# Hybrid pooling and RG-LRU step on 8 cores: loads ahead of the role branch, and the final norm's inputs made on TensorE

## The chip, the cores and the metric

One Trainium2 chip, all 8 NeuronCores, one launch. The metric is the device time in microseconds (us) of the slowest core; everything is in float32. Cores 0 to 6 run the *long* role, core 7 runs the *short* role. Both roles stand in one program, and each engine branches to its role at the start.

## The reference

One layer of a decoder trunk on 512 prompt tokens and 8 sequences of 8 new tokens, width 2048:

```
proj = x @ w_in            -> u_a (1024), gate_a (1024), u_b, gate_b, m_a, m_b (2048 each)
y_a  = ((windowed means of u_a - u_a) @ pool_w, per group) * pool_scale * silu(gate_a)
xc   = causal conv (4 taps) of u_b;  r, i = sigmoid(16 blocks of 128x128 on xc + bias)
a    = exp(-8 r softplus(-L));  b = sqrt(1-a^2) * i * xc;  h = scan(a, b);  y_b = h * silu(gate_b)
merged = sigmoid(m_a+b0) * (y_a @ w_proj_a) + sigmoid(m_b+b1) * (y_b @ w_proj_b)
out  = merged @ w_out
y    = layernorm(2**0.25 * x + out) * ln_g + ln_b
```

It also returns the last rows of u_a and u_b and the last h of each sequence.

## The kernel before, in words

**Work and roles.** Every core makes 64 prompt tokens of its own; the weights, some 120 MB, are streamed whole by each core. The recurrence needs all tokens before its own, so a long core computes `u_b` and the recurrence for 512 tokens (its 448 earlier ones and its 64), channel tile by channel tile (16 tiles of 128 channels), and everything else for its 64 tokens alone. The short core makes the first 64 prompt tokens and all 64 new ones: 128 tokens, no history.

**Stream.** All weights come as blocks of 512 KB (128 partitions x 1024 floats) through SP's queue into places of `raw` (4 places for `u_b` weights; 16 others on a long core, 14 on the short one), and at the end also into `tail_raw`. `Plan` writes out by hand the order of TensorE's steps (`steps`) and the order of blocks (`blocks`); per block it knows the place and the block that was there before, and `sync_program` (L539) waits for `block_used` of that one before it issues the load. The kinds are `u_b` (two blocks a tile), `x` (long core: 8 blocks with x of all 512 tokens) and `row` (weights of a row product for the own tokens: `u_a`, `gate_a`, `gate_b`, `m_a`, `m_b`, `proj_a`, `proj_b`, and at the end `out` on the short core, `pair` on a long one). `u_b` on long cores is made of three fp32r products of high and low parts (L611 to L613), for which ScalarE (L770) and VectorE (L928) split every `u_b` and `x` block. Row products on long cores have 64 tokens as the stationary side, so two of them stand side by side in the upper and lower half of a bank (L674). On the short core `u_b` is L600, and rows are split (L661 to L663) up to `m_b`.

**Head.** In `build`, SP loads `role_sb` and one block, the first of `u_b` (L1350), and then branches by role. After the branch a long core issues x blocks 0, 1, 2 (L552), three small loads (L554 to L556), x block 3, the second `u_b` block (L558), and the other x blocks. The short core issues `x_own` in four parts of 256 KB (L532), then the second `u_b` block, then rows. Its x stands in a buffer of its own.

**End of a long core.** The steps after the last `u_b` tile are: six rows of `proj_b`, `gates` of tile 15, the eight other rows of `proj_b` part 0, then `PROJ_B_LAST` (the last two blocks of each of 4 panels, in the order of `pair_last`: panel 0 block 6, panel 1 block 6, panel 0 block 7, ...), with transposes of the merged rows (`turn`, L737), and 32 `pair` blocks: `pair` q multiplies the merged rows by two panels of `w_out` into one bank (first panel in partitions 0 to 63, second in 64 to 127). `pair` 0 and 1 each take 16 blocks and end in a bank each. When a pair is complete VectorE makes z = 2**0.25 * x + bank (L1071) and its `bn_stats` (L1072). x in this layout comes by a load of POOL's queue, `x_rows` (L1287). After both: `bn_aggr` (L1183), one product with `fold` on TensorE (L750) that joins the two halves' moments, a few small steps, and two `scalar_tensor_tensor` a pair (L1196: (z - mean) * gamma; L1197: * rstd + beta), then the store. gamma and beta come as rows broadcast to 64 partitions twice, four loads of 256 KB in `norm_load` (L1248): gamma when `proj_b` panel 0's part 0 ends, beta and `fold` when panel 0's part 1 ends. gamma lies over `bias`, beta and `fold` in the region that `x_s` had.

## Time and profile before

| | us |
|---|---|
| median of 3 runs | 457.75 |
| the profiled execution, device time | 457.95 |
| its span on the slowest core (core 3, long) | 456.1 |
| its span on core 7 (short) | 455.6 |
| spans of the other long cores | 450.9 to 455.4 |

The device time of the profiled execution is 1.85 us over the span of its slowest core. Durations and moments below are from that execution; moments are us from the first instruction of the core named. "Pieces of the chain" are the work that ended last, followed back. In a timeline, the square bracket says how long the engine sat idle before and what ended it. A float32 product of 512 columns shows as two MATMUL records; MATMUL durations overlap, so the step from one start to the next is the real price.

### The profile page before, as it was taken

The numbers are of one execution on the slowest core, as the hardware profiler recorded it, in microseconds if no ns is written. First come the engines' busy times: TensorE is split into PE (matmuls) and PEld (weight loads), VectorE is DVE, ScalarE is ACT, GpSimd is POOL, SyncE is SP. The second block draws the span as 40 slices with busy tenths as digits, with TensorE's granted clock in tenths as the row PEclk, the third lists the DMA queues.
The fourth block names the chain that finished last, engine by engine and source line by source line (L and its number), as shares of the span: only waits on it lengthen the run. The fifth ranks groups of instructions, "written<-read, shape, count | busy, mean of one in ns | idle before, by whom it ended". The sixth has DMA issues, their size and how long they took to land.

```text
span 456.1 us, 5247 instructions; the slowest of 8 cores (450.9 to 456.1 us)
## 1 busy us (share of the span) xinstructions
PE 422.5 (93%) x1862; PEld 235.5 (52%) x1862; DVE 243.4 (53%) x363; ACT 180.6 (40%) x241; POOL 32.7 (7%) x69
## 2 busy tenths in 40 slices
PE   6689999999999999999999999999999998699960
PEld 2447465385747475656564747474838383123210
DVE  2547645545374747473748474747464845652113
ACT  3433362343544461516553626364444444320000
POOL 1220101010000000010101010100000100110000
PEclk9898999999999999999999999999999999979995
DMA  6999999997999999889998999999999899999942
GB/s 193 329 341 343 306 347 322 329 319 215 294 304 322 306 283 300 286 284 306 341 336 298 308 298 299 330 332 305 338 284 341 263 349 325 346 306 336 331 187 52
DMA packets 40259, 137.26 MB, mean 301 GB/s; under 512 B 4835, under 2 KB 7043, under 8 KB 40098
## 3 DMA queue, kind: packets, MB, share of 16 engines
q1 hardware_dynamic: 36946, 131.56, 88.7%
q10 hardware_dynamic: 2688, 3.56, 2.4%
q0 software_dynamic: 592, 1.73, 1.4%
q8 instruction: 17, 0.28, 0.3%
q14 instruction: 16, 0.13, 0.1%
HBM read 136.21 MB, written 0.62 MB: 300 GB/s over the span
## 4 chain that ended last, share of the span: by engine, by line
PE 81%; DMA 8%; DVE 4%; SPq 2%; ACT 2%; issue 2%; DVEq 0%; ACTq 0%
PE ps L674 34%; PE ps L611 13%; PE ps L613 12%; PE ps L612 12%; DMA sb_all_raw<-ub_w 4%; DMA sb_long_tail_raw<-row_w 4%; PE ps L623 2%; PE ps L625 2%; PE ps L624 2%; PE ps L686 2%; SPq L552 1%; PE ps L737 1%; PE ps L697 1%; DVE sb_long_val L1102 1%; SPq L560 1%
## 5 line engine op out<-in xcount | busy, mean ns | idle before, releaser
L674 PE MATMUL ps<-sb_all_raw,sb_long_x_own 128*64 128x512 f32 x512 | 115.0, 596 | 0.0
L611 PE MATMUL ps<-sb_long_x_s,sb_long_hi 128*128 128x512 f32 x256 | 104.3, 408 | 9.2 <-DVE sb_long_x_s L928 6.4
L613 PE MATMUL ps<-sb_long_x_s,sb_long_lo 128*128 128x512 f32 x256 | 102.6, 401 | 0.0
L612 PE MATMUL ps<-sb_long_x_s,sb_long_hi 128*128 128x512 f32 x256 | 102.4, 400 | 0.0
L674 PEld LDWEIGHTS ps<-sb_all_raw,sb_long_x_own 128*64 128x64 f32 x512 | 36.7, 137 | 68.3 <-issue 67.8
L611 PEld LDWEIGHTS ps<-sb_long_x_s,sb_long_hi 128*128 128x128 f32 x256 | 48.9, 191 | 34.2 <-issue 8.9
L613 PEld LDWEIGHTS ps<-sb_long_x_s,sb_long_lo 128*128 128x128 f32 x256 | 48.8, 191 | 11.8
L612 PEld LDWEIGHTS ps<-sb_long_x_s,sb_long_hi 128*128 128x128 f32 x256 | 48.9, 191 | 11.1
L928 DVE TENSOR_TENSOR sb_long_lo<-sb_all_raw,sb_long_hi 128x1024 fp32r<-128x1024 f32 x32 | 39.1, 1222 | 24.1 <-ACT sb_long_hi L770 24.1
L993 DVE SCALAR_TENSOR_TENSOR sb_long_gx<-sb_long_i_tanh,sb_long_conv_x 128x512 f32<-128x512 f32 x16 | 11.1, 693 | 56.3 <-ACT sb_long_i_tanh L812 56.3
L770 ACT ACTIVATE sb_long_hi<-sb_all_raw 128x1024 fp32r<-128x1024 f32 x32 | 33.4, 1046 | 9.6 <-DMA sb_all_raw<-ub_w 4.9
L977 DVE SCALAR_TENSOR_TENSOR sb_long_conv_x<-sb_long_conv_ext,sb_long_params,sb_long_conv_x 128x512 f32<-128x512 f32 x48 | 35.9, 748 | 1.4
L1215 POOL TENSOR_TENSOR sb_long_small_lo<-sb_long_small_raw,sb_long_small_hi 128x256 fp32r<-128x256 f32 x16 | 14.7, 920 | 281.2 <-ACT sb_long_small_hi L786 281.2
L811 ACT ACTIVATE sb_long_r_tanh<-ps,sb_long_bias_ri 128x512 f32<-128x512 f32 x16 | 11.0, 690 | 57.5 <-PE ps L625 52.9
L794 ACT ACTIVATE sb_long_conv_ext<-ps 128x512 f32<-128x512 f32 x16 | 9.6, 599 | 53.1 <-PE ps L613 48.6
L804 ACT ACTIVATE sb_long_conv_x_hi<-sb_long_conv_x 128x512 fp32r<-128x512 f32 x16 | 10.1, 630 | 50.4 <-DVE sb_long_conv_x L977 50.4
L674 PE MATMUL ps<-sb_all_raw,sb_long_yb_s 128*64 128x512 f32 x104 | 24.0, 613 | 4.3 <-DVE sb_long_val L1102 4.3
L836 ACT ACTIVATE sb_long_low<-ps 64x512 f32<-64x512 f32 x18 | 10.7, 594 | 33.2 <-PE ps L674 32.7
L1102 DVE TENSOR_TENSOR sb_long_val<-ps,sb_long_low 64x512 f32<-64x512 f32 x18 | 12.2, 680 | 20.8 <-ACT sb_long_low L836 20.7
L1004 DVE SCALAR_TENSOR_TENSOR sb_long_root<-sb_long_decay,sb_long_root 128x512 f32<-128x512 f32 x16 | 11.1, 693 | 18.9 <-ACT sb_long_root L824 18.8
L824 ACT ACT_TABLE_LOAD x16 | 20.5, 1283 | 0.3
L1033 DVE TENSOR_TENSOR_SCAN sb_long_root<-sb_long_decay,sb_long_gx 128x512 f32<-128x512 f32 x16 | 19.6, 1224 | 0.5
(111 smaller groups left out, 407.4 us busy)
## 6 DMA issues: line engine op xcount, KB each, us to landing
sb_all_raw<-row_w SPq DMA_DIRECT2D x190, 512.0 KB, 13.3
sb_all_raw<-ub_w SPq DMA_DIRECT2D x32, 512.0 KB, 11.3
sb_long_tail_raw<-row_w SPq DMA_DIRECT2D x18, 512.0 KB, 18.2
sb_all_raw<-long_x SPq DMA_DIRECT2D x8, 512.0 KB, 10.8
sb_long_small_raw<-lru_w ACTq DMA_DIRECT2D x15, 128.0 KB, 6.5
sb_long_pool_w<-pool_w ACTq DMA_DIRECT2D x1, 1024.0 KB, 14.7
sb_long_bias<-b_merge SPq DMA_DIRECT2D x8, 128.0 KB, 7.6
sb_long_silu_a<-long_x_rows POOLq DMA_DIRECT2D x1, 512.0 KB, 6.2
```

The lines of the kernel that those rows point to most:

```text
L611: pe.matmul(out, hi, b.x_s[:, k, 0:r.u], start=k == 0, stop=False)
L612: pe.matmul(out, hi, b.x_s[:, k, r.u:], start=False, stop=False)
L613: ins = pe.matmul(out, lo, b.x_s[:, k, 0:r.u], start=False, stop=k == DT - 1)
L674: ins = pe.matmul(out, x, w, start=begin, stop=end)
L770: act.activation(dst, src, ACT.Copy).then_inc(s.hi_ready, 1)
L824: act.activation(b.root[:, :], b.half[:, :], ACT.Sqrt, scale=0.25).then_inc(s.root_ready, 1)
L928: dve.tensor_tensor(dst, src, f32(hi), ALU.subtract).then_inc(s.dve_lo, 1)
L977: ins = dve.scalar_tensor_tensor(out=b.conv_x[:, :], in0=b.conv_ext[:, k:k + X], scalar=col(CONV_W + k * DT), in1=b.conv_x[:, :], op0=ALU. ...
L993: dve.scalar_tensor_tensor(out=b.gx[:, :], in0=b.i_tanh[:, :], scalar=1.0, in1=b.conv_x[:, :], op0=ALU.add, op1=ALU.mult).then_inc(s.gated, 1)
L1033: dve.tensor_tensor_scan(b.root[:, :], b.decay[:, :], b.gx[:, :], 0.0, ALU.mult, ALU.add).then_inc(s.h_ready, 1)
L1102: dve.tensor_tensor(b.val[0:tok, u % 2, :], src, b.low[0:tok, :], ALU.add).then_inc(s.row_val, 1)
L1215: pool.tensor_tensor(b.small_lo[:, :], b.small_raw[:, :], f32(b.small_hi[:, :]), ALU.subtract).then_inc(s.small_lo, 1)
```

## The change

1. **Head.** Four blocks instead of one are issued ahead of the branch: first `u_b` block, two blocks `x_head` (new input), second `u_b` block. On a long core the two are x blocks 0 and 1, and the order of blocks is now `u_b` 0, x 0, x 1, `u_b` 1, x 2, ...; they take the last two places of `raw` (`HEAD_PLACE`), where the ring of other blocks now starts. On the short core they are all of `x_own` (two loads of 512 KB with 4 KB a partition), which now lies in those two places, not used by its ring; its four loads after the branch are gone.
2. **gamma and beta on long cores.** `norm_load` goes. One load of 32 KB from ScalarE's queue (in the head, behind `pool_w`) brings 8 rows: the four 512-column pieces of `ln_g` and of `ln_b`, and beside them 0/1 columns that select one row for 64 partitions. A new step `norm` on TensorE, ahead of `proj_b` panel 0 block 6, multiplies them in 4 products of 8 partitions into the banks that `u_b` and the gates had. ScalarE copies gamma to SBUF at its program's end (2 copies of 512 columns); beta stays in PSUM.
3. **Residual on long cores.** `x_rows` and its 512 KB load go. `fold` grows to 128 KB: its second half is 2**0.25 times the identity. In the first block of each `pair`, TensorE waits for `fold` and adds 8 products (x on chip as the stationary side, 128 columns each) into the bank. L1071 goes; `bn_stats` and the norm's first step read the pair's bank in PSUM.

The short core's end stays as it is.

```diff
@@ Plan
+                if n == 0 and t == 0:
+                    self.block(("u_b", 0, 0))
+                    for part in range(HEAD_X if r.older else 0):
+                        self.block(("x", part))
+                    self.block(("u_b", 0, 1))
+                elif n and t % (UB_TICKS // UB_PARTS) == 0:
                     self.block(("u_b", n, t * UB_PARTS // UB_TICKS))
...
+            if self.r.halves and self.units[u] == PROJ_B_LAST[0] and h == PROJ_B[1][0]:
+                self.step(("norm",))
...
+        if self.r.older:
+            rows = rows[-HEAD_X:] + rows[:-HEAD_X]
@@ sync_program
-        if j < FIRST_STREAMED:
+        if j < UB_PARTS + (HEAD_X if r.older else 0):
             continue
-        if not r.older and block == ("u_b", 0, 1):
-            for part in range(OWN_PARTS):
-                x_own(part)
@@ tensor_program
+        if kind == "pair" and h == 0:
+            pe.wait_ge(s.fold_landed, 16)
+            for c in range(4):
+                for a in range(2):
+                    k = (2 * p + a) * PANEL // P + c
+                    ins = pe.matmul(bank[OWN * a:OWN * (a + 1), c * P:(c + 1) * P], b.x_own[:, k, r.look:], b.fold[:, P:], start=False, stop=False)
...
+    def norm():
+        pe.wait_ge(s.norm_landed, 16)
+        pe.wait_ge(s.ub_copied, DT)
+        pe.wait_ge(s.i_ready, DT)
+        for i, bank in enumerate(BANK_GAMMA + BANK_BETA):
+            ins = pe.matmul(ps[:, bank, :], b.bias[0:NORM_ROWS, 1, i * P:(i + 1) * P], b.bias[0:NORM_ROWS, 0, :], start=True, stop=True)
+        ins.then_inc(s.norm_spread, 1)
@@ scalar_program
+            if r.halves:
+                act.dma_start(b.bias[0:NORM_ROWS, :, :].rearrange("p a n -> p (a n)"), io[r.name + "_norm"]).then_inc(s.norm_landed, 16)
...
+    if r.halves:
+        act.wait_ge(s.norm_spread, 1)
+        for q, bank in enumerate(BANK_GAMMA):
+            act.activation(b.gamma[:, q * PANEL:(q + 1) * PANEL], ps[:, bank, :], ACT.Copy).then_inc(s.gamma_ready, 1)
@@ vector_program
         if kind == "pair":
-            z = b.z[:, p * PANEL:(p + 1) * PANEL]
             dve.wait_ge(s.block_used, plan.done[j])
-            dve.wait_ge(s.rows_landed, 16)
-            then(dve.scalar_tensor_tensor(out=z, in0=z, scalar=ALPHA, in1=ps[:, BANK_ROW[u % 2], :], op0=ALU.mult, op1=ALU.add), s.out_step)
-            mark(dve.bn_stats(b.stats[:, p, :], z), s.z_stats)
+            mark(dve.bn_stats(b.stats[:, p, :], ps[:, BANK_ROW[u % 2], :]), s.z_stats)
...
-            then(dve.scalar_tensor_tensor(out=z, in0=z, scalar=b.shift[:, 0:1], in1=b.gamma[:, cols], op0=ALU.subtract, op1=ALU.mult), s.rest_step)
-            dve.scalar_tensor_tensor(out=z, in0=z, scalar=b.rstd[:, 0:1], in1=b.beta[:, cols], op0=ALU.mult, op1=ALU.add).then_inc(s.normed, 1)
+            bank = BANK_ROW[plan.at["unit", "pair", q, 0] % 2]
+            then(dve.scalar_tensor_tensor(out=z, in0=ps[:, bank, :], scalar=b.shift[:, 0:1], in1=b.gamma[:, cols], op0=ALU.subtract, op1=ALU.mult), s.rest_step)
+            dve.scalar_tensor_tensor(out=z, in0=z, scalar=b.rstd[:, 0:1], in1=ps[:, BANK_BETA[q], :], op0=ALU.mult, op1=ALU.add).then_inc(s.normed, 1)
@@ pool_program
-                pool.dma_start(b.z[:, :], io[r.name + "_x_rows"]).then_inc(s.rows_landed, 16)
...
-                norm_load(b.gamma, 0)
...
                 pool.dma_start(b.fold[:, :], io[r.name + "_fold"]).then_inc(s.fold_landed, 16)
-                norm_load(b.beta, 1)
@@ build
-            for j in range(FIRST_STREAMED):
-                place = plans[0].raw[j]
-                sp.dma_start(raw[:, place, :], io["ub_w"][j]).then_inc(landed[place], 16)
+            sp.dma_start(raw[:, 0, :], io["ub_w"][0]).then_inc(landed[0], 16)
+            for i in range(HEAD_X):
+                sp.dma_start(raw[:, HEAD_PLACE + i, :], io["x_head"][i]).then_inc(landed[HEAD_PLACE + i], 16)
+            sp.dma_start(raw[:, 1, :], io["ub_w"][1]).then_inc(landed[1], 16)
```

## Rows read from the trace of the kernel before

**Rows 1.** Spans and granted clock of the cores.
```profile
core 3: 456.1 us, clock 0.973
...
core 7: 455.6 us, clock 0.964
```
**Rows 2.** Stretches of core 3: PE, PEld, DVE, ACT, POOL busy (count), PEclk, DMA share, GB/s.
```profile
0.00:10.00 10.00, 7.03 (x12) 2.84 (x12) 1.94 (x5) 3.60 (x4) 0.52 (x5) 1.00 0.66 189
10.00:20.00 10.00, 7.33 (x24) 5.52 (x24) 5.76 (x5) 4.24 (x4) 1.49 (x3) 0.83 0.99 314
...
200.00:250.00 50.00, 50.00 (x224) 28.06 (x222) 30.74 (x43) 22.78 (x31) 3.32 (x7) 1.00 0.93 307
...
400.00:410.00 10.00, 9.29 (x38) 2.67 (x36) 4.89 (x8) 3.12 (x6) 0.45 (x1) 0.79 1.01 297
...
420.00:430.00 10.00, 10.00 (x48) 3.12 (x44) 0.00 (x0) 0.00 (x0) 0.00 (x0) 1.00 0.99 327
```
**Rows 3.** Chain that ended last on core 3, in order of time: two DMA pieces.
```profile
13.48 18.21 DMA sb_all_raw<-ub_w
...
424.94 17.25 DMA sb_long_tail_raw<-row_w
```
**Rows 4.** Timeline of core 3, SP's issues in the head: start, us.
```profile
1.14 0.38 SPq L1350 DMA_DIRECT2D sb_all_raw<-ub_w  x1
2.93 1.28 SPq L552 DMA_DIRECT2D sb_all_raw<-long_x  x3
...
7.26 0.67 SPq L558 DMA_DIRECT2D sb_all_raw<-ub_w  x1
```
**Rows 5.** Chain of core 7, its head.
```profile
2.87 4.63 issue
7.50 0.35 SPq L532
```
**Rows 6.** Stretches of core 7, same columns as rows 2.
```profile
0.00:10.00 10.00, 7.97 (x12) 3.14 (x12) 0.55 (x2) 1.49 (x2) 2.05 (x8) 1.00 0.28 73
10.00:20.00 10.00, 3.82 (x16) 3.29 (x16) 1.39 (x2) 1.26 (x2) 0.47 (x1) 0.67 0.93 201
```
**Rows 7.** DMA issues of core 3: KB each, median us from issue to landing.
```profile
sb_long_bias<-long_norm POOLq DMA_DIRECT2D x2, 256.0 KB, 8.8
...
sb_long_fold<-long_fold POOLq DMA_DIRECT2D x1, 64.0 KB, 6.8
```
**Rows 8.** Timeline of POOL's queue on core 3.
```profile
200.07 0.60 POOL L1287 DMA_DIRECT2D sb_long_silu_a<-long_x_rows  x1 [0.39 <-issue]
...
357.51 1.06 POOL L1248 DMA_DIRECT2D sb_long_bias<-long_norm  x2 [2.04 <-DVE sb_long_val L1096]
...
397.72 0.59 POOL L1293 DMA_DIRECT2D sb_long_fold<-long_fold  x1
```
**Rows 9.** Timeline of PE on core 3, its end.
```profile
386.06 7.95 PE L674 MATMUL ps<-sb_all_raw,sb_long_yb_s 128*64 128x512 f32 x36
398.33 1.98 PE L674 MATMUL ps<-sb_all_raw,sb_long_yb_s 128*64 128x512 f32 x4 [4.33 <-DVE sb_long_val L1102]
...
415.50 14.89 PE L674 MATMUL ps<-sb_all_raw,sb_long_m_s 128*64 128x512 f32 x68
...
441.06 1.08 PE L674 MATMUL ps<-sb_long_tail_raw,sb_long_m_s 128*64 128x512 f32 x4 [0.18 <-DMA sb_long_tail_raw<-row_w]
442.33 1.08 PE L674 MATMUL ps<-sb_long_tail_raw,sb_long_m_s 128*64 128x512 f32 x4 [0.19 <-DMA sb_long_tail_raw<-row_w]
```
**Rows 10.** Timeline of DVE on core 3, the end.
```profile
443.45 0.69 DVE L1071 SCALAR_TENSOR_TENSOR sb_long_silu_a<-sb_long_silu_a,ps 128x512 f32<-128x512 f32 x1 [10.31 <-PE ps L674]
444.17 0.69 DVE L1072 BATCH_NORM_STATS2 sb_long_stats<-sb_long_silu_a 128x6 f32<-128x512 f32 x1
```
**Rows 11.** Chain of core 7: products of 128 columns, and its end.
```profile
345.32 1.78 PE ps L600 x16
...
394.83 48.08 PE ps L674 x112
```

More of the change, by code:

```diff
@@ L53 @@
 UB_RAW, UB_HI, AHEAD = 4, 2, 6
+HEAD_X = 2
 USE, LAG, EDGE_LAG, LAST_LAG = 3, 10, 8, 4
@@ L281, in ranks @@
             latest[raw[j]] = j
-        self.raw, self.raw_before, streamed, self.raw_count = raw, before, {}, {}
+        streamed = {} if self.r.older else {HEAD_PLACE + i: 1 for i in range(HEAD_X)}
+        self.raw, self.raw_before, self.raw_count = raw, before, {}
         for j in range(n):
@@ L380 @@
 ROLES = (LONG, SHORT)
+HEAD_PLACE = max(r.ring for r in ROLES) - HEAD_X
 def inputs_of(r):
-    s = {"x_rows": (P, PW) if r.halves else (r.tok, D),
-         "keep": (P, r.starts), "mean": (P, 2 * GROUPS, r.tok) if r.halves else (r.xo, GROUPS, r.tok)}
-    if not r.older:
-        s |= {"x_own": (P, DT, r.xo)}
-    else:
-        s |= {"x": (X_PARTS, P, X_K * r.u)}
+    s = {"keep": (P, r.starts), "mean": (P, 2 * GROUPS, r.tok) if r.halves else (r.xo, GROUPS, r.tok)}
+    if r.older:
+        s |= {"x": (X_PARTS - HEAD_X, P, X_K * r.u)}
     if r.halves:
-        s |= {"norm": (2, 2, 1, PW), "fold": (P, P)}
+        s |= {"norm": (NORM_ROWS, 2 * PANEL), "fold": (P, 2 * P)}
+    if not r.halves:
+        s |= {"x_rows": (r.tok, D)}
     if r.samples:
@@ L455, in allocate @@
            [("x_s", [P, DT, 2 * (r.xo if r.raw_ub else r.u)], F32R)],
-           [("tail_raw", [P, r.tail_raw, HALF]), ("m_s", [P, DT, r.tok]), *([("beta", [P, PW]), ("fold", [P, P]), ("off", [P, 1])] if r.halves else [("z", [P, D])]),
+           [("tail_raw", [P, r.tail_raw, HALF]), ("m_s", [P, DT, r.tok]), *([("gamma", [P, PW]), ("fold", [P, 2 * P]), ("off", [P, 1])] if r.halves else [("z", [P, D])]),
             ("stats", [P, PANELS, 6]), ("moments", [P, 2]), ("var", [P, 1]), ("dev", [P, 1]), ("rstd", [P, 1]), ("shift", [P, 1])])
@@ L738, in turn @@
         ins.then_inc(s.turn_done, 1)
-    do = {"u_b": u_b, "gates": gates, "row": row, "look": look, "mix": mix, "turn": turn}
+    do = {"u_b": u_b, "gates": gates, "row": row, "look": look, "norm": norm, "mix": mix, "turn": turn}
     for i, (what, *which) in enumerate(plan.steps):
@@ L1451 @@
             mean[r.look + np.arange(r.tok), g, np.arange(r.tok)] -= 1
-        rows = stream[r.hist:]
         if r.halves:
```

65 lines of the change are left out of this document (30 added, 35 removed).

## The prediction

> **What bounds the kernel now.** I read the spans of all cores first. Two kinds of core end almost together: long core 3 at 456.1 us and the short core 7 at 455.6 [rows 1]. A change to one role alone can therefore win next to nothing, so each role needs its own sum, and the time is that of the later one.
>
> On a long core I read the stretches next. In its middle TensorE is busy all the time while the DMA share is 0.93 (stretch 200:250) [rows 2]: TensorE sets the pace and the stream has a little slack. The chain of waits then shows the two places where a transfer decides. The first is a `u_b` block issued at 13.48 that lands 18.21 us later [rows 3]: the head is a queue of blocks, and from its end at 31.7 TensorE's chain runs to about 377. The second is the last `w_out` block, issued at 424.94 and landed 17.25 us later [rows 3]. In the timeline of PE's end, 68 records go through in 14.89 us, 0.22 a record, 0.88 us a block of four; the last blocks follow each other at 442.33 - 441.06 = 1.27 us, each ended by its DMA [rows 9]. So from about 430 the queue, full since some 360, decides. After the last block come 12 us of steps on VectorE and of stores.
>
> On the short core the head is worse. SP takes the branch at 2.87 and issues nothing for 4.63 us, until 7.50 [rows 5]; core 3 issues at 2.93 [rows 4]. The short core moves 73 GB/s in the first 10 us and 201 in the next ten [rows 6], core 3 189 and 314 [rows 2].
>
> **Part 1, the head, long core.** x 0 is issued at 2.93 today [rows 4]. Ahead of the branch it would follow the first block by one issue, 1.14 + 0.38 = 1.52: 1.4 us earlier. x 1 gains the same; the second `u_b` block moves from 7.26 to about 2.4. Moved past it in SP's queue are three small loads and x 2, x 3: SP reaches the branch about three issues (1.3 us) later but has three fewer (3.31 - 2.93, twice, and 0.67, together about 1.4) behind it, so x 2 and the small loads go out up to 0.8 later, and from x 4 on all go out about 0.7 earlier. The four blocks give the queue 2 MB, over 6 us of work at 327 GB/s (stretch 420:430) [rows 2], so those later issues starve nothing. The gain is that of the queue's start, 1.4 at most, and 0.7 (SP's own gain) if the queue is not full before. I take 1.2, nearer to the row of x 0 since the share is 0.99 from 10 us on [rows 2]. From 31.7 the chain is TensorE's, which shifts as a whole; the extra issue on ScalarE (about 0.5 us for the 32 KB of `norm`) stands ahead of tile 0's copy, while PE's next wait is on the `u_b` block behind, so it costs nothing; uncovered it would cost 0.5.
>
> **Part 1, short core.** By 20 us core 3 has moved (189 + 314) x 10 us = 5.0 MB and core 7 (73 + 201) x 10 us = 2.7 MB [rows 2, 6]. If four blocks are in the queue before the branch, the 2 MB last until about 9, and SP is back at 7.50: the idle time vanishes, and x comes in 4 KB pieces instead of 2 KB. 2.3 MB at 327 GB/s is 7.0 us; if only the issues gain (7.50 to 12.1 is spent on four x loads), it is 4.6 less whatever the branch costs more. I take 6, with 3 to 8 as ends. The short core's stream is full from 20 to 300, then TensorE sets its end with 112 records in 48.08 us [rows 11], with no load in the way; both shift. Core 7: 455.6 - 6 = 449.6. It is then no longer the slowest.
>
> The stall after the branch is a fetch of instructions by the look of it: the short role stands second in the program. The Trainium skill (Runtime: NRT & Kernel Launch, Instruction fetch mechanics) says the same: a taken branch outside the loaded pages has to fetch its target by DMA first. That speaks against this change, as 2 MB of weights would be in the engines ahead of that fetch; the page DMA: Bandwidth & Descriptors (Queues, rings and completion order) says an engine takes its queues in turn, by which the fetch would not wait for them. By the first alone the branch costs more than 4.63, by both about the same; no row of before shows a fetch with a full queue behind a branch.
>
> **Part 2, gamma and beta.** Removed: four loads of 256 KB, the first pair issued at 357.5, the other just behind `fold` at about 398 [rows 7, 8], both in the stretch in which the queue is full to the end. 1 MB is two blocks, at the last blocks' pace 2 x 1.27 = 2.5 us [rows 9]; at the 297 GB/s of the stretch 400:410 [rows 2] 3.5. `fold` grows by 64 KB, 0.2 us. The queue's end moves by 2.3 to 3.3 us; I take 2.3, since the last landings go at that pace. The other end is nothing, if TensorE takes over (below).
>
> Added on PE: four products of 8 partitions, 512 columns, full 128 outputs. The nearest row is the short core's float32 product of that shape: 48.08 / 112 = 0.43 a record, two a product [rows 11], 3.4 us in all; half of that if it ran like the half-width ones, 1.7. Where: after the eight rows behind `gates`, ahead of panel 0 block 6. In the row of 36 records this is the ninth block; then PE waits 4.33 us for VectorE's value of the last part-0 panel [rows 9]. The products' own waits (the last tanh of the gates, the last `u_b` copy, a load of the head) are over by then. So 3.4 us fall into a hole of 4.33 and cost nothing; queued behind them are panel 0 block 6, which then ends about 0.9 before the hole does, and the ring place that it frees, which a queue 17 us deep doesn't miss. Without the hole they would cost 3.4. They also fill it: today the granted clock falls from 2.4 to 1.2 GHz behind the hole. Its mean in 400:410 is 0.79 [rows 2], that is 4.2 us at the lower level with 2.1 us of work lost, and the first four records after the hole take 1.98 us where four take 1.08 later on [rows 9], partly before 400. PE may save up to 2.8 us there. ScalarE's two copies of gamma stand where it has nothing else to do.
>
> **Part 3, the residual.** The removed 512 KB are issued at 200 [rows 8], where PE sets the pace [rows 2]: no gain. Added on PE, twice: 8 products of 128 columns. Like the short core's 16 records of 128 columns, 1.78 us each time [rows 11]; if the two halves run beside each other as in L674, 0.9. Together 1.8 to 3.6 us of PE. PE's own end without DMA waits would be: about 10 blocks were left at 428.4, 428.4 + 10 x 0.88 = 437.2, against 443.4 in fact, so 6.2 us of PE are covered by the queue. New: 437.2 - 1.2 (head) - 2.8 to 0 (clock) + 1.8 to 3.6 = 435.0 to 439.6. The queue's end gives 443.4 - 1.2 - 2.3 = 439.9. The queue still decides, barely. `fold` is issued at 397.7 and lands in 6.8 [rows 7, 8], so at about 404 with the head's gain; PE wants it at about 405 at the earliest (409.2 today, less 1.2 and 2.8). A miss stalls PE alone, within its cover.
>
> At the very end L1071 goes: 444.17 - 443.45 = 0.7 us [rows 10]. `bn_stats` then reads PSUM; L1071 with one PSUM operand takes the 0.69 that L1072 takes without [rows 10], so I add nothing; were each of the five operations that now read PSUM 0.1 slower, the gain would be 0.2.
>
> The Trainium skill (VectorE: DVE Perf Modes, The TRN2 errata) gives PSUM sources 62 cycles of 0.96 GHz more than SBUF ones. By it the five operations cost an estimated 0.3 us more and the 0.7 shrinks to 0.4; the two equal rows above don't show it, for one of two operands.
>
> **The sum.** Core 3: 456.1 - 1.2 - 2.3 - 0.7 = 451.9; with the 1.85 us around the span 453.75. The profiled execution stands 0.2 over the median, so 453.5, against 457.75: 0.9% faster. Cores 1 and 5 end within a microsecond of core 3 today and have the same sum. A measurement of this kernel tells about 2% (9 us) from no change, so I expect "within".
>
> **Rivals.**
> (a) *The short core keeps the end.* Its branch costs 3 to 4 us more behind the queued blocks. Then its gain is 2 to 3 us: span 453, time 455. For: today the engines are nearly idle during the 4.63 us, then they would be full. Against: the queue has work until 9, so the first 1.5 us of delay are covered. The Trainium skill's rule on branches (Runtime: NRT & Kernel Launch, Instruction fetch mechanics) is the reason to fear it; no row here prices it.
> (b) *PE takes over the tail, with no gain from the removed loads.* The hole keeps its clock loss and the residual runs at 3.6: end of PE at 439.6 to 440.5, and with less head gain span 453, time 455. For: cover and added work are nearly equal. Against: 0.9 us of hole is little to lose the clock on.
> (c) *Slower than before.* PE's added products are not covered: they come at 1.2 GHz (6.9 us instead of 3.4) and behind the hole instead of in it, and the residual costs 3.6: 437.2 - 1.2 + 6.9 + 3.6 = 446.5 against 443.4, less the 0.7: span 458.5, time 460. It decides from the point where added PE work on the path passes 8 us (443.4 + 0.7 - 437.2 + 1.2). Against: the products' inputs are all ready when the hole opens.
> (d) *The gain is larger:* both loads' megabyte is worth 3.3 us and the head 1.5, PE keeps up: 456.1 - 1.5 - 3.3 - 0.7 = 450.6, time 452 or below, if the loads hold up the slowest DMA engine more than their bytes say.
> (e) *The head doesn't do what it says on a long core:* the queue's rate alone limits it, so that it gains SP's 0.7 and no more: 454.
>
> **How the numbers follow.** The forecast 453.5, with (e) in its own spread, 0.62; (a) 0.12; (b) 0.12; (d) 0.10; (c) 0.04. The range takes in (a), (b), most of (d) and the unknowns of each term: 450.5 to 457.0. Faster by over 2% needs 448.6, beyond every term's end together (1.5 + 3.5 + 0.7 = 5.7 us on core 3) and also more than 6 from the short core: 0.04. Slower by over 2% needs 466.9, beyond (c) but for two such things at once: 0.03. Within: 0.93.
>
> **What would show it.** Head, long: the first x load at about 1.5, the deciding `u_b` block landed at about 30.5. Short: SP's first issue after the branch at 7.5 to 9 and the first 20 us over 4.5 MB; its span under 451. Tail: 8 records of the new products of about 0.43 inside the old hole, no 4 us wait there, clock near 1 in 400:410; the last block landed near 438.5, still waited for by PE. End: no L1071, `bn_stats` at 0.7 right after the last product. Wrong I would be if the short core is still within a microsecond of the slowest, if PE's last blocks don't wait for DMA (then the price was PE's), or if the last block lands less than 2 us earlier than the head's shift explains.

## The result, and the profile after it

The changed kernel takes 453.08 us (median of 4 runs), the kernel before took 458.12 beside it; the ratio is 0.9885 [0.9856, 0.9914]. One of the four runs behind 458.12 took 513.26 us, in a slower state of the chip that the ratio leaves out. The forecast was 453.5 with 450.5 to 457.0, "within 2%". So the time came out, 0.4 us off. How it came about is another matter: of the three terms of the sum, one was too large, one too small, the clock that was to come back did not, and what ends last on a long core was in this execution mostly no longer what the forecast named.

The spans of the cores in the profiled execution (453.09 us):

```profile
core 3: 450.1 us, clock 0.976
...
core 5: 451.3 us, clock 0.982
...
core 7: 448.2 us, clock 0.968
```

Core 3 stood at 456.1 and core 7 at 455.6 [rows 1]. Core 5 now ends last; a forecast of 451.9 was made for the long cores.

**The short core's head.** The chain of core 7, its start:

```profile
4.09 8.15 issue
12.24 0.35 SPq L569
```

The stall of 4.63 us behind the branch [rows 5] has become 8.15. Its stretches, in the columns of rows 6:

```profile
0.00:10.00 10.00, 7.87 (x12) 3.14 (x12) 0.48 (x1) 1.49 (x2) 0.20 (x4) 1.00 0.73 184
10.00:20.00 10.00, 3.81 (x32) 3.65 (x32) 2.76 (x6) 3.25 (x5) 2.32 (x4) 1.00 0.78 202
```

The first ten microseconds move 184 GB/s instead of 73, as four blocks are queued, but the next ten stay at 202 against 201 [rows 6]: the queue runs dry before SP is back. 3.9 MB by 20 us, where the forecast wanted over 4.5.

**The long core's head.** Stretches of core 3, in the columns of rows 2:

```profile
0.00:10.00 10.00, 7.07 (x12) 2.84 (x12) 1.80 (x4) 3.31 (x4) 0.52 (x5) 1.00 0.71 192
10.00:20.00 10.00, 5.96 (x18) 4.41 (x18) 5.93 (x5) 5.35 (x6) 3.12 (x4) 0.83 0.97 317
...
380.00:390.00 10.00, 7.80 (x28) 2.83 (x28) 3.27 (x6) 7.08 (x9) 0.00 (x0) 0.83 1.00 349
...
400.00:410.00 10.00, 8.63 (x54) 3.13 (x52) 6.24 (x10) 3.14 (x6) 0.00 (x0) 0.96 0.99 298
...
430.00:440.00 10.00, 8.74 (x42) 2.88 (x38) 1.71 (x4) 0.00 (x0) 0.00 (x0) 1.00 0.35 118
```

x is issued at 1.57 as planned, yet the core moves 192 and 317 GB/s where it moved 189 and 314 [rows 2]: 0.06 MB more in 20 us. It is no matter of this core alone: the means of the seven long cores over the first 20 us are 263 GB/s before and 264 after. From 3 to 5 us they move more than before (344 and 314 GB/s in the two microseconds, against 307 and 149), from 5 to 7 less (132 and 236 against 236 and 295). An issue 1.4 us earlier brought almost no byte earlier by 10 or 20 us.

**The end of a long core.** The timeline of PE on core 3 (start, us, line, form, count, in brackets the idle time before it and what ended it):

```profile
384.44 8.39 PE L683 MATMUL ps<-sb_all_raw,sb_long_yb_s 128*64 128x512 f32 x32
392.77 3.69 PE L711 MATMUL ps<-sb_long_bias 8*128 8x512 f32 x8
396.39 2.78 PE L683 MATMUL ps<-sb_all_raw,sb_long_yb_s 128*64 128x512 f32 x8
398.95 2.79 PE L683 MATMUL ps<-sb_long_tail_raw,sb_long_yb_s 128*64 128x512 f32 x8
402.35 1.08 PE L683 MATMUL ps<-sb_long_tail_raw,sb_long_yb_s 128*64 128x512 f32 x4 [0.60 <-DVE sb_long_val L1130]
...
408.76 1.04 PE L689 MATMUL ps<-sb_long_fold,sb_long_x_own 128*64 128x128 f32 x16
...
415.00 2.74 PE L683 MATMUL ps<-sb_all_raw,sb_long_m_s 128*64 128x512 f32 x12
...
418.45 14.76 PE L683 MATMUL ps<-sb_all_raw,sb_long_m_s 128*64 128x512 f32 x68
433.04 5.32 PE L683 MATMUL ps<-sb_long_tail_raw,sb_long_m_s 128*64 128x512 f32 x24
```

The four products (L711, 8 records) take 3.6 us from start to next start and stand in the old hole; of the wait of 4.33 us [rows 9] 0.60 is left.

The granted clock needs care. In 400:410 it is 0.96 instead of 0.79 [rows 2], which looks as if it had come back. But 380:390 has 0.83 here and 1.00 on this core of the kernel before, and the 8 records right behind the products take 2.78 us where 8 take 1.94 at full clock. The low stretches have moved to earlier moments, and over all of 375:415 the clock of core 3 is the same (so is the mean of the long cores, 0.92). The kernel before, then the changed one, in the columns of rows 2:

```profile
375.00:415.00 40.00, 32.77 (x141) 11.39 (x141) 23.86 (x38) 12.80 (x20) 3.40 (x8) 0.91 1.01 332
```

```profile
375.00:415.00 40.00, 36.44 (x159) 12.65 (x160) 22.01 (x36) 13.76 (x22) 2.34 (x6) 0.91 1.00 331
```

TensorE's way through this part has not become shorter either. From its first record behind the last gates to its first `pair` block in `raw` it takes 415.50 - 386.06 = 29.4 us on core 3 before, and 415.00 - 384.44 = 30.6 after, 29.7 without the 0.87 of the residual that now lies in it; the means of the seven long cores are 29.0 and 28.9.

The residual (L689) takes 0.87 us per pair, the low end of the forecast. The last 24 records follow without any wait for a DMA, where the last two blocks each had one before [rows 9], and the DMA share of 430:440 is 0.35: on this core TensorE, not the queue, now sets the end. The last blocks, issued at 417.4 at the latest, landed after 17.5 to 19.0 us, by 436.4 and not near the forecast 438.5; in the kernel before the last one landed at 442.2 [rows 3]. VectorE's end:

```profile
438.41 0.70 DVE L1100 BATCH_NORM_STATS2 sb_long_stats<-ps 128x6 f32<-128x512 f32 x1 [6.17 <-PE ps L683]
...
440.86 0.75 DVE L1226 SCALAR_TENSOR_TENSOR sb_long_silu_a<-ps,sb_long_shift,sb_long_gamma 128x512 f32<-128x512 f32 x1
```

The pass of L1071 is gone, and `bn_stats` takes 0.70 from PSUM against 0.69 from SBUF [rows 10]. From the end of the last product to the core's end it is 11.8 us in the mean of the long cores, 1.0 less than before.

### The profile page after: what moved, and what is told of

Same layout as the page of the kernel before. It is cut to its first block, busy times and chain, and to the rows that moved or that the text cites. A ratio compares the mean times of both kernels' runs of the same rounds, so it can differ in the third digit from the quotient of the medians.

```text
span 451.3 us, 5321 instructions; the slowest of 8 cores (444.9 to 451.3 us)
## 1 busy us (share of the span) xinstructions
PE 424.1 (94%) x1902; PEld 236.7 (52%) x1902; DVE 242.0 (54%) x361; ACT 181.2 (40%) x243; POOL 29.6 (7%) x64
## 4 chain that ended last, share of the span: by engine, by line
PE 82%; DMA 9%; SPq 3%; DVE 3%; ACT 1%; issue 1%; DVEq 0%; ACTq 0%
PE ps L683 37%; PE ps L620 12%; PE ps L622 11%; PE ps L621 11%; DMA sb_all_raw<-ub_w 5%; DMA sb_all_raw<-long_x 3%; PE ps L632 2%; PE ps L634 2%; PE ps L633 2%; PE ps L701 1%; SPq L569 1%; PE ps L762 1%; PE ps L711 1%; PE ps L722 1%; SPq L561 1%
## 5 line engine op out<-in xcount | busy, mean ns | idle before, releaser
L620 PE MATMUL ps<-sb_long_x_s,sb_long_hi 128*128 128x512 f32 x256 | 103.4, 404 | 10.2 <-DVE sb_long_x_s L959 6.8
L622 PE MATMUL ps<-sb_long_x_s,sb_long_lo 128*128 128x512 f32 x256 | 101.3, 396 | 0.0
L621 PE MATMUL ps<-sb_long_x_s,sb_long_hi 128*128 128x512 f32 x256 | 101.2, 395 | 0.0
L620 PEld LDWEIGHTS ps<-sb_long_x_s,sb_long_hi 128*128 128x128 f32 x256 | 48.1, 188 | 36.4 <-DVE sb_long_x_s L959 10.1
L621 PEld LDWEIGHTS ps<-sb_long_x_s,sb_long_hi 128*128 128x128 f32 x256 | 48.1, 188 | 10.6
L683 PE MATMUL ps<-sb_all_raw,sb_long_yb_s 128*64 128x512 f32 x104 | 25.3, 640 | 0.0
## 6 DMA issues: line engine op xcount, KB each, us to landing
sb_all_raw<-ub_w SPq DMA_DIRECT2D x32, 512.0 KB, 11.8
```

Of the source, the lines that this page charges most:

```text
L620: pe.matmul(out, hi, b.x_s[:, k, 0:r.u], start=k == 0, stop=False)
L621: pe.matmul(out, hi, b.x_s[:, k, r.u:], start=False, stop=False)
L622: ins = pe.matmul(out, lo, b.x_s[:, k, 0:r.u], start=False, stop=k == DT - 1)
L683: ins = pe.matmul(out, x, w, start=begin, stop=end)
```

## The experiments

Twelve kernels ran, in three groups of four; each group shared one chip and the runs of the kernel before on it. That kernel took 458.7 us on the first chip, and 462.3 and 462.4 on the other two (its long cores 2.6 and 2.5 us longer, core 7 5.2 and 5.5), so only differences from the kernel before on the same chip are compared. The time of a kernel is that of its slowest core and hides what happens on the others. So the table has, beside the ratio, the change of the mean span of the long cores 0 to 6 and of core 7's span, each with its standard error, over 4 to 12 runs of each kernel and 15 to 31 of the kernel before. The run again is the changed kernel once more, on the third chip; 4.0 to 5.0 us less on the long cores, 5 to 8 on core 7 and a ratio of 0.984 to 0.99 were expected of it, and all three came.

| run | ratio [95%] | long cores, us | core 7, us |
|---|---|---|---|
| head_only | 0.9981 [0.9963, 0.9999] | -0.43 ± 0.13 | -4.4 ± 1.0 |
| tail_only | 0.9925 [0.9900, 0.9950] | -3.65 ± 0.17 | -3.0 ± 1.1 |
| products_only | 0.9947 [0.9915, 0.9980] | -3.76 ± 0.17 | -0.5 ± 1.2 |
| residual_only | 0.9986 [0.9967, 1.0005] | -0.56 ± 0.20 | -2.6 ± 1.2 |
| loads_back | 0.9952 [0.9904, 1.0000] | -1.63 ± 0.23 | -4.3 ± 1.5 |
| no_norm_loads | 1.0007 [0.9971, 1.0044] | -3.99 ± 0.19 | +1.2 ± 0.6 |
| products_late | 0.9965 [0.9919, 1.0010] | -0.83 ± 0.14 | -1.9 ± 1.2 |
| head_less | 0.9834 [0.9746, 0.9921] | -5.06 ± 0.25 | -5.7 ± 1.5 |
| again (the change itself) | 0.9891 [0.9836, 0.9945] | -4.84 ± 0.31 | -6.5 ± 0.7 |
| no_residual | 0.9886 [0.9840, 0.9933] | -4.48 ± 0.15 | -4.9 ± 1.0 |
| short_first | 0.9918 [0.9886, 0.9949] | -1.91 ± 0.20 | -7.1 ± 1.2 |
| head_more | 0.9853 [0.9812, 0.9893] | -4.03 ± 0.18 | -8.7 ± 1.0 |

### The parts alone

**head_only**: the kernel before, with the issues ahead of the branch, x in the ring's last two places and `x_own` as a view of them on the short core; norm, residual and their loads as before.

```diff
+            for i in range(HEAD_X):
+                sp.dma_start(raw[:, HEAD_PLACE + i, :], io["x_head"][i]).then_inc(landed[HEAD_PLACE + i], 16)
+            sp.dma_start(raw[:, 1, :], io["ub_w"][1]).then_inc(landed[1], 16)
```

> The head alone: two blocks of u_b and the two head blocks of x ahead of the branch; the long cores' end is that of the kernel before. Theory 1 (the two parts act on different cores): core 7 falls from 455.6 to 448-450 as with the whole change, the long cores keep their 70-72 us from the last gates step to the end, and lose 0 to 0.7 us in all, so cores 1, 3 or 5 end last at 454.5-456 and the time is 456.5-458. Theory 2 (my forecast's head: 1.2 us on every long core): long cores at 454 or less, time 455.5-456.5. Theory 3 (core 7's 7.4 us were variation between executions and not the head): core 7 stays within 2 us of 455.6.

Measured: theory 1. Core 7 falls by 4.4 us to 450.5, the long cores by 0.43, and the time by 0.2%, since a long core ends last in 10 of the 11 runs.

**tail_only**: the rest of the change; the head is the kernel before's.

```diff
+            if self.r.halves and self.units[u] == PROJ_B_LAST[0] and h == PROJ_B[1][0]:
+                self.step(("norm",))
...
+            mark(dve.bn_stats(b.stats[:, p, :], ps[:, BANK_ROW[u % 2], :]), s.z_stats)
```

> The end of the long cores alone (gamma and beta by products, residual by TensorE); the head is the kernel before's. Theory 1: long cores fall to 450-452 as with the whole change, core 7 stays at 454-456 and ends last, so the time is 457-458, nothing won. Theory 2 (the head matters for the long cores as well): long cores at 451.5-453. Theory 3 (core 7 gained because its neighbours on the chip ask for 1.5 MB less each): core 7 falls to about 450 with its head unchanged, and the time is near 453.5.

Measured: the long cores fall by 3.65 to 450.2, theory 1. For core 7 neither number holds cleanly: 451.9 on average, anywhere between 447.2 and 456.8 in single runs. So "nothing won" failed: core 7 ended last in only 5 of 10 runs, and the time fell by 0.75%. The two halves together are -0.43 - 3.65 = -4.1 on the long cores and -4.4 - 3.0 = -7.4 on core 7; the whole change has -4.84 ± 0.31 and -6.5 ± 0.7, on another chip.

**products_only**: of the end, only gamma and beta by products; the rows of x are loaded and added by VectorE as before.

```diff
-                norm_load(b.gamma, 0)
...
-                norm_load(b.beta, 1)
...
+            ins = pe.matmul(ps[:, bank, :], b.bias[0:NORM_ROWS, 1, i * P:(i + 1) * P], b.bias[0:NORM_ROWS, 0, :], start=True, stop=True)
```

> The selecting products alone: the broadcast loads of gamma and beta (1 MB per long core) are gone, four products stand in the old hole; the residual is added by VectorE from the loaded rows as before, and the head is as before. Theory 1 (the DMA queue set the end and 1 MB less is 2.3-3.3 us): the long cores' stretch from the last gates step to the end falls by 2.3-3 of the 3.8 us, clock near 0.95 in 400:410, PE no longer waits for its last blocks; long cores at 452.5-454. Theory 2 (only the products' clock effect counts, bytes do not): the last block lands as before (439-442) and the end moves by less than 1 us. The device's time in either is held by core 7 near 457-458.

Measured: -3.76 us, all of what the end wins and more than theory 1 gave. One half of that expectation is wrong: PE still waits for its last blocks. PE's timeline on core 3 of products_only:

```profile
432.09 4.69 PE L678 MATMUL ps<-sb_long_tail_raw,sb_long_m_s 128*64 128x512 f32 x20
436.94 1.08 PE L678 MATMUL ps<-sb_long_tail_raw,sb_long_m_s 128*64 128x512 f32 x4 [0.17 <-DMA sb_long_tail_raw<-row_w]
```

The last block lands 442.19 - 436.81 = 5.4 us earlier on this core and 2.8 in the mean of the seven, and it is still the last thing that PE waits for, on all seven long cores.

**residual_only**: 32 more products of 128 columns, no rows load, no L1071, output sums read in PSUM; gamma and beta loaded as before.

```diff
+        if kind == "pair" and h == 0:
+            pe.wait_ge(s.fold_landed, 16)
...
-            then(dve.scalar_tensor_tensor(out=z, in0=z, scalar=ALPHA, in1=ps[:, BANK_ROW[u % 2], :], op0=ALU.mult, op1=ALU.add), s.out_step)
```

> The residual alone: x added by TensorE from SBUF (32 more products of 128 columns), the rows load of 0.5 MB and the pass of 0.7 us on VectorE gone, output sums read from PSUM by the norm; gamma and beta are loaded by broadcast as before. Theory 1: the 0.7 us of VectorE and part of the 0.5 MB (0 to 1.4 us of the queue) are won, the products' 1.8 us lie in PE's waits for DMA: long cores 0.7-1.5 us shorter, and the hole of 4.3 us with its low clock stays. Theory 2 (PE's work at the end is not covered): the 1.8 us show and the long cores gain nothing or lose 1 us.

Measured: -0.56 ± 0.20, just below theory 1's 0.7 to 1.5: about the 0.7 of L1071, and nothing to be seen for the 0.5 MB.

### Bytes or clock, and who sets the end

**loads_back**: the changed kernel, loading 0.98 MB by broadcast where gamma and beta were loaded.

```diff
+            if i == plan.at["end", plan.at["unit", "proj_b", 0, 0]]:
+                pool.wait_ge(s.row_val, plan.at["unit", "m_b", PANELS - 1, 0] + 1)
+                pool.wait_ge(s.pool_stored, 16 * r.pool_stores)
+                spare_load(0)
...
+                spare_load(1)
```

> The changed kernel, whose long cores also load 0.98 MB by broadcast at the two places where gamma and beta were loaded, into lanes that nobody reads; the products stay in the hole. The long cores (0 to 6) had a mean span of 449.4 in the changed kernel and 453.9 in the kernel before. Theory 1 (what the products won was the queue's bytes): they return by 2.3-3.3 us, to 452-453, PE waits for its last blocks again though its clock in 400:410 is near 0.95. Theory 2 (it was the clock after the hole): they stay at 449-450.4. For core 7, which loads nothing more itself: theory 3 (its neighbours' bytes cost it time) says 1 to 3 us more than the 447.6 of the changed kernel, else no change.

Measured: -1.63 against the change's own -4.84 (another chip) and the -5.06 of its near copy head_less (this chip), so 3.2 to 3.4 us are given back with the products in the hole: theory 1. Core 7's -4.3 ± 1.5 against -5.7 ± 1.5 in head_less can't tell whether its neighbours' bytes cost it time. PE on core 5 of loads_back waits for block after block again:

```profile
438.14 1.08 PE L683 MATMUL ps<-sb_long_tail_raw,sb_long_m_s 128*64 128x512 f32 x4 [0.15 <-DMA sb_long_tail_raw<-row_w]
439.54 1.08 PE L683 MATMUL ps<-sb_long_tail_raw,sb_long_m_s 128*64 128x512 f32 x4 [0.32 <-DMA sb_long_tail_raw<-row_w]
441.15 2.29 PE L683 MATMUL ps<-sb_long_tail_raw,sb_long_m_s 128*64 128x512 f32 x8 [0.53 <-DMA sb_long_tail_raw<-row_w]
```

**no_norm_loads**: the kernel before without the loads of gamma and beta and without products.

```diff
-                norm_load(b.gamma, 0)
...
-            then(dve.scalar_tensor_tensor(out=z, in0=z, scalar=b.shift[:, 0:1], in1=b.gamma[:, cols], op0=ALU.subtract, op1=ALU.mult), s.rest_step)
+            then(dve.scalar_tensor_tensor(out=z, in0=z, scalar=b.shift[:, 0:1], in1=z, op0=ALU.subtract, op1=ALU.mult), s.rest_step)
```

> The kernel before, whose long cores don't load gamma and beta; the norm's two passes take the sums themselves in their place, so the scale and the shift by gamma and beta are left out there. No products: the hole of 4.3 us and its low clock stay. Theory 1 (bytes): long cores fall by 2.3-3.3 us, to 450.5-451.5, though the clock in 400:410 stays near 0.8. Theory 2 (clock): they stay at 453-454. Both at once: 452 or so here and 451 or so with the loads back in the changed kernel.

Measured: -3.99 ± 0.19 on the long cores, with the hole and its clock untouched. Core 3's stretch 400:410 has a granted clock of 0.80:

```profile
400.00:410.00 10.00, 9.43 (x38) 2.58 (x36) 5.32 (x9) 3.14 (x6) 0.00 (x0) 0.80 1.00 305
```

So the loads alone are worth it, without the products and with the clock still low. The time itself did not move (1.0007), as core 7 held it in all 11 runs. The 3.99 is more than 1.05 MB at 327 or at 297 GB/s, 3.2 or 3.5 us [rows 2]. Where the rest may come from is seen in the 12 us behind the first pair of loads. Core 3 of the kernel before, then of no_norm_loads:

```profile
355.00:367.00 12.00, 12.00 (x57) 5.22 (x53) 9.10 (x12) 5.25 (x7) 1.26 (x3) 1.00 0.86 241
```

```profile
355.00:367.00 12.00, 12.00 (x56) 5.46 (x53) 9.10 (x12) 4.86 (x6) 0.05 (x1) 1.00 1.00 295
```

While the broadcasts are in flight the core moves fewer bytes in all: over cores 0 to 5 the means are 277 and 302 GB/s, 12 x 25 = 0.3 MB, 0.9 us. That would fit the gap, but most of it is made up right behind. In 367:380 the long cores of the four kernels with loads there (before, head_only, residual_only, loads_back) move 342 to 349 GB/s in the mean, those of the eight without 320 to 333. Over 345:380 it is 311 to 315 against 313 to 320, some 1%, or 0.1 MB and 0.4 us. Whether that is the gap is not shown.

**products_late**: the changed kernel with the products ahead of the last pair's second half.

```diff
-            if self.r.halves and self.units[u] == PROJ_B_LAST[0] and h == PROJ_B[1][0]:
+            if self.r.halves and self.units[u] == LONG_LAST[-1] and h == PAIR_EARLY:
```

> The changed kernel with the four products of gamma and beta moved out of the hole to the last stretch of PE, ahead of the second half of the last pair's rows. Theory 1 (after the change PE sets the end): the products' 3.4-3.7 us show in full, and the hole costs its low clock again, 0.5 to 2.8 us: long cores 453-455.5. Theory 2 (the queue still sets the end, as I forecast): less than 1.5 us more than 449.4.

Measured: -0.83, so 4.2 us worse than head_less on the same chip and 4.0 than again on another: theory 1. PE's timeline on core 3 of products_late has the hole, the slow records behind it, and the products at full price:

```profile
396.66 1.98 PE L683 MATMUL ps<-sb_all_raw,sb_long_yb_s 128*64 128x512 f32 x4 [4.32 <-DVE sb_long_val L1130]
...
431.14 3.69 PE L711 MATMUL ps<-sb_long_bias 8*128 8x512 f32 x8
434.76 1.94 PE L683 MATMUL ps<-sb_all_raw,sb_long_m_s 128*64 128x512 f32 x8
436.53 5.32 PE L683 MATMUL ps<-sb_long_tail_raw,sb_long_m_s 128*64 128x512 f32 x24
```

On core 1 the first lines behind the products read otherwise:

```profile
430.60 3.70 PE L711 MATMUL ps<-sb_long_bias 8*128 8x512 f32 x8
434.22 2.67 PE L683 MATMUL ps<-sb_all_raw,sb_long_m_s 128*64 128x512 f32 x8
436.67 6.34 PE L683 MATMUL ps<-sb_long_tail_raw,sb_long_m_s 128*64 128x512 f32 x24
```

```profile
430.00:435.00 5.00, 5.00 (x16) 1.74 (x14) 0.70 (x1) 0.67 (x2) 0.00 (x0) 1.00 0.87 313
435.00:440.00 5.00, 5.00 (x18) 1.55 (x16) 0.00 (x0) 0.42 (x1) 0.00 (x0) 0.66 0.08 29
```

TensorE was busy all the time through the products, and yet the granted clock falls right behind them, to 0.66 over 435:440. The 32 records behind them take 8.8 us on cores 1, 2, 4, 5 and 6, and 7.1 on cores 0 and 3, where the clock stays. No long core waits for its last block there. So the place in the hole is worth 4.0 to 4.2 us. The products are 3.6 of it; the 1.7 us of clock on five of seven cores, and some 0.4 us that this stretch takes longer with an empty hole, are partly offset by waits for DMA that head_less has and this kernel has not. For the 0.4: from the last gates to the first `pair` block in `raw`, less the residual's 0.87, the long cores take 28.7 to 29.0 us in the mean in the seven kernels with the products in the hole, and 29.0 to 29.3 in the five without.

**no_residual**: the change without its part 3.

```diff
-        if kind == "pair" and h == 0:
-            pe.wait_ge(s.fold_landed, 16)
...
+            then(dve.scalar_tensor_tensor(out=z, in0=z, scalar=ALPHA, in1=ps[:, BANK_ROW[u % 2], :], op0=ALU.mult, op1=ALU.add), s.out_step)
```

> The changed kernel without its residual by TensorE: head and products stay, the rows are loaded (0.5 MB) and added by VectorE as before. Theory 1 (the residual's part is a draw on the long cores: 32 products at 0.054 us are 1.7 us more on PE, which now sets the end, against 0.7 us of VectorE, 0.2 of the moments' product and 0.5 MB of the queue less): long cores within 0.5 us of the changed kernel. Theory 2 (PE sets the end and the products show in full): long cores 0.8-1 us shorter than the changed kernel. Theory 3 (removed bytes count here too): 0.5-1.5 us longer.

Measured: 0.36 ± 0.34 us longer on the long cores, nothing in the time (0.9886 against 0.9891): theory 1, a draw, though theory 3's low end is not excluded. Its chain on core 3 ends with a DMA again (start, us, what):

```profile
420.79 17.99 DMA sb_long_tail_raw<-row_w
```

Counting the long cores whose chain at the end runs through the last block's DMA shows how near the two limits are: 7 of 7 in the kernel before, products_only, residual_only, loads_back and no_residual; 1 of 7 in the change as first profiled and in tail_only; 4 of 7 in the same change on the third chip (again), 7 of 7 in its near copy head_less on the second; 0 of 7 in products_late. These are counts from one execution each.

### The head

**head_less** and **head_more** change what is queued ahead of the branch, 1.5 and 3 MB.

```diff
-        if j < UB_PARTS + (HEAD_X if r.older else 0):
+        if j < (UB_PARTS + HEAD_X - 1 if r.older else 1):
...
-            sp.dma_start(raw[:, 1, :], io["ub_w"][1]).then_inc(landed[1], 16)
```

> The changed kernel with the second block of u_b issued behind the branch again: 1.5 MB are queued ahead of it instead of 2 (0.5 in the kernel before, where SP came back at 7.4; 2 MB: 11.3-12.2). Theory 1 (the instructions behind the far branch are fetched behind the queued bytes): SP's next issue on core 7 comes at 9.7-11, in line between these. Theory 2 (the stall has one length once anything more is queued): 11.3-12.2 again. Core 7's span within 1.5 us of the changed kernel's 447.6; on the long cores the second u_b block is issued 0.5 us later and nothing else changes, mean 449.2-450.

```diff
+        if kind == "u_b" and which[0] == 1:
...
+            continue
...
-            sp.dma_start(raw[:, 1, :], io["ub_w"][1]).then_inc(landed[1], 16)
+            for i in range(1, 4):
+                sp.dma_start(raw[:, i, :], io["ub_w"][i]).then_inc(landed[i], 16)
```

> The changed kernel with the two blocks of u_b for n = 1 queued ahead of the branch as well: 3 MB in place of 2. SP came back at 7.1-7.5 us with 0.5 MB queued, 11.65 with 1.5, 11.3-12.5 with 2. Theory 1 (the instructions' packets wait for all bytes queued before them): 14.5-16. Theory 2 (they wait for a bounded number of bytes): 11.3-12.8 again, and the queue then covers the stall: core 7 moves 4.6 MB or more in its first 20 us against 3.9 and gains 1-3 us. On the long cores 1 MB now stands ahead of x's later blocks, which u_b needs first: 0 to 2.5 us longer.

SP's next issue on core 7 of head_less, then of head_more:

```profile
11.65 0.35 SPq L567 DMA_DIRECT2D sb_all_raw<-ub_w  x1
```

```profile
12.33 4.24 SPq L572 DMA_DIRECT2D sb_all_raw<-row_w  x6
```

With 0.5 MB queued SP came back at 7.50, with 1.5 at 11.65, with 2 at 12.24 (11.46 in again) and with 3 at 12.33: the moment at which SP is back moves once and then stays, theory 2 of both. What it waits for can be seen in the packets. Core 7 from 3 to 7 us, the DMA view (queue, kind: packets, MB, share), of the kernel before; the changed kernel has no instruction packet in that stretch, and these from 7 to 10.5:

```profile
q14 instruction: 4, 0.03, 4.9%
q8 instruction: 1, 0.02, 1.9%
```

```profile
q14 instruction: 3, 0.02, 5.2%
q8 instruction: 1, 0.02, 2.4%
```

In again and head_only one and two instruction packets come before 7 us, in the other kernels with the new head none. So the fetch of the role's instructions goes through the same DMA engines and gets its turn some 3.5 us later when they are full, but not behind everything queued. The Trainium skill (Runtime: NRT & Kernel Launch, Instruction fetch mechanics) says that a jump out of the loaded instructions fetches its target by DMA; by that rule, the packets agree. The other engines are held too. ScalarE's first issue on core 7 comes at 5.9 to 7.0 us in the five kernels with the old head and at 9.9 to 12.0 in the nine with the new one. VectorE's first instruction of its role, at 7.4 to 8.2 before, comes at 11.2 to 12.6 in seven of the nine, but at 8.63 in again and 7.59 in head_only.

In head_more the bytes cover the stall: core 7 moves 4.8 MB in its first 20 us and gains 8.7 ± 1.0, 2.2 ± 1.2 more than the change on the same chip. The long cores pay 0.8 ± 0.4 for it, most of it core 6 (-1.5 where again has -5.0), and as a long core ends last in 4 of its 5 runs the time is that of the change: 0.9853 [0.9812, 0.9893] against 0.9891 [0.9836, 0.9945]. It is no version that can be told from it. head_less is on the other chip's scale (-5.06 and -5.7), also the same.

**short_first**: the changed kernel with SP's branch the other way round.

```diff
+            with engine.If(role == 1):
+                program(engine, nc, SHORT, buffers[1], plans[1], s, *more)
+            with engine.Else():
+                program(engine, nc, LONG, buffers[0], plans[0], s, *more)
...
-            by_role(sp, sync_program, io, landed)
+            short_first(sp, sync_program, io, landed)
```

> The changed kernel with the two roles of SP's branch swapped: the short core's program follows the branch, the long cores' stands behind it; the other engines branch as before. If the stall belongs to the far side of the branch, SP's next issue on core 7 comes at 3.9-4.2 us instead of 11.3-12.5 and on the long cores at 7.5-12 instead of 3.9-4.2; core 7 moves over 4.8 MB in its first 20 us and gains 1-3 us more, while the long cores, whose 2 MB ahead of the branch last until 9-11 us, lose 0.5-3 us. If the stall were core 7's own (its position on the chip, its other loads), nothing moves.

SP on core 7, then on core 3:

```profile
3.91 1.81 SPq L569 DMA_DIRECT2D sb_all_raw<-row_w  x3
```

```profile
12.20 0.35 SPq L561 DMA_DIRECT2D sb_all_raw<-long_x  x1
```

The stall has changed cores: it belongs to the far side of the branch. The long cores lose 2.9 us against again, within what was expected. But core 7 gains nothing measurable (-7.1 ± 1.2 against -6.5 ± 0.7), though it moved 5.6 MB in its first 20 us instead of 4.1. That part of the expectation is not borne out, nor quite excluded by 0.6 ± 1.4. In the profiled executions the lead is 1.5 MB at 20 us, still 1.2 at 100, and gone by 300, as 65.2 MB follow from 100 to 300 against 66.4. SP alone was swapped: ScalarE's first issue on core 7 still comes at 11.90.

**What makes core 7's span vary.** Its stretches 100:300 of the profiled executions, against its spans, in the kernels with the new head:

| run | GB/s in 100:300 | span, us |
|---|---|---|
| the change | 339 | 448.2 |
| head_only | 332 | 449.5 |
| head_more | 331 | 451.7 |
| again | 332 | 452.3 |
| no_residual | 328 | 455.1 |
| short_first | 326 | 457.2 |
| products_late | 323 | 461.2 |
| head_less | 321 | 458.5 |
| loads_back | 321 | 459.8 |

In these 200 us the DMA share is 0.99 to 1.00 on core 7: it takes what it gets. 332 against 321 GB/s over 200 us is 2.2 MB, 6.6 us. In the pair of profiles shown above, core 7 is ahead by 1.1 MB at 20 us but by only 0.5 at 60, 1.5 us of the queue; the rest of the 7.4 us comes later. A head worth 4 us is easily covered by it in a single execution, which is why means over many runs are needed, and why the 7.4 us of one pair of profiles must not all be put down to the head.

## Why the prediction was right, and where it was wrong

**Each role its own sum: right.** head_only and tail_only won 0.2 and 0.75% where both together won 1.15%. A core of the other role ended last in 10 of 11 runs of head_only, and in 5 of 10 of tail_only.

**Head, long core, 1.2 us: wrong.** It was 0.43 ± 0.13. The step took the gain "nearer to the row of x 0", from its issue. The bytes moved by 10 and 20 us hardly changed; what was issued earlier waited longer in the queue, whose rate limits the head, by these rows, from its first blocks on. That was rival (e), which the forecast held in its own spread.

**Head, short core, 6 us: mis-sized, by rival (a)'s mechanism.** "The idle time vanishes" failed: the branch came to cost 3.5 us more, as (a) said, and the queue ran dry. The gain by itself is 4.4 ± 1.0, inside the 3 to 8. Core 7 was the slowest in none of the change's first four runs and in two of five on the third chip; in the mean the head gave 4.4 and the tail's part 3.0 more, and of the latter I can't say why. Its neighbours' smaller loads are not shown to be the cause: no_norm_loads takes 1 MB off each and core 7 gains nothing there (+1.2 ± 0.6). Where the 0.5 MB of `x_rows` go, core 7 has -2.6 ± 1.2 (residual_only), and where they return it is 1.6 ± 1.2 behind again (no_residual); that hints at them, but is too near its error to count.

**Gamma's and beta's loads, 2.3 us (to 3.3): mis-sized, too low.** 3.76 ± 0.17 with the products, 3.99 ± 0.19 without. It was priced at the last blocks' pace, 1.27 us each, the lower of its two ends; the loads cost more than even their bytes at 297 GB/s, 3.5 us. Rival (d) came near this.

**The products are free in the hole: right**, 3.6 us in a hole of 4.33, and products_late gives the price without it, 4.0 to 4.2 us more. **The clock, up to 2.8 us: wrong.** "They also fill it" holds of the time and not of the clock: the granted clock is low behind the products instead of behind the hole, 0.91 over 375:415 in both kernels on core 3, and TensorE's way from the gates to the pairs is shorter by 0.1 us in the mean (some 0.4 over all kernels, see products_late) and not by up to 2.8. The prediction had this at 2.8 to 0, so the range took it in. The loads' removal wins its 4 us with the clock still low (no_norm_loads).

**"The queue still decides, barely": wrong for six of seven long cores in the profile after**, right for four of seven of the same kernel on another chip. That PE's last blocks don't wait for DMA was one of the prediction's own signs of being wrong. PE's own end was forecast at 435.0 to 439.6 and came at 438.4 on core 3. That it hit was in part luck. The count behind it was one block short: the 68 records of rows 9 end at 430.4 and nine blocks follow in the trace, 430.4 + 9 x 0.88 = 438.3 and not 437.2, so 5.1 us and not 6.2 were covered by the queue. The clock gave nothing back, and this core was through with its gates 1.6 us earlier than before. The queue ended earlier than the forecast 439.9, its last block landed by 436.4, since the loads were worth more. Here PE took over, as in rival (b), but with the removed loads' gain kept. This cap would explain why a larger gain from the loads did not shorten the total further.

**Residual 1.8 to 3.6 us of PE, rows load nothing, L1071 0.7: right.** 1.74 us of PE; -0.56 ± 0.20 alone. The 0.3 us that five operations on PSUM were estimated to cost don't show: 0.70 against 0.69 and 0.75 against 0.75. On top of the products it is a draw (0.36 ± 0.34): there its PE work comes out of PE's small slack.

**The sum.** 451.9 for core 3 against 450.1, and 451.3 for the slowest. The head's 0.8 too much and the loads' 1.5 too little partly cancelled, and PE's end capped what was left; that the result was nearer than its terms is luck.

**Slower (c): not so.** Even with the products out of the hole the long cores stayed 0.83 us below those of the kernel before.

**Open:** the tail's 3.0 ± 1.1 us on core 7, and why short_first's earlier bytes brought it nothing. Both are of the size of the spread that its rate in the middle makes.

## What to carry to other kernels

When different cores end together, read the mean span of each group over several runs, not the kernel's time: a part that wins 4 us on seven cores can move the time by nothing. A load that is removed from a full queue pays by its bytes or more, while an issue made earlier at a start where all cores load at once may pay almost nothing: look at the bytes moved by 10 and 20 us. Work put into an engine's wait for another engine is free only there; the same four products cost 4 us elsewhere. And before you say that a clock has come back, read it over the whole part: a low stretch may only have moved out of the window that you looked at.

## What was unexpected of the hardware

With 0.5 MB queued on the core's DMA engines, SP comes back from a far branch at 7.1 to 7.5 us; with 1.5 to 3 MB at 11.3 to 12.5: the instruction packets come mostly between 7 and 10.5 us, where five were there from 3 to 7. The Trainium skill (DMA: Bandwidth & Descriptors, Queues, rings and completion order) says that an engine takes its queues in turn, a whole packet at a time. The fetch here waits 3.5 us more, though not for all that is queued; no run shows how much of it is such turns.

Four products with 8 partitions kept TensorE busy for 3.6 us, and the granted clock was low right behind them, in the hole (8 records in 2.78 us instead of 1.94) and outside it (0.66 over 435:440 on core 1 of products_late, and slow records on five of the seven long cores).

While broadcast loads of 256 KB are in flight the core's whole rate is lower, 277 against 302 GB/s over 12 us; in the 13 us behind them it is higher, 344 against 328.

Reading PSUM costs VectorE little here: 0.70 us against 0.69 for `bn_stats`, and 0.75 for the norm's second pass with one operand in PSUM, as with none.
